# Six two-tensor operations of every mixer made by GpSimd instead of VectorE

## The diff under test

Six operations of each mixer move from VectorE's program to GpSimd's: the recurrence input `XC*TR` (slot 18), the gated output `GATE*TI` (slot 21), and the sums `asum` (23), `csum` (24), `cqs` (25) and `cqs2` (36). Their operands, slots and signals stay. Two get a wait more, for results of VectorE that were in order by themselves before. In slot 21 the gated output stands ahead of GpSimd's copy of the recurrence state.

```diff
@@ vector_program, mixer
-                if sl == 18:
-                    dve.wait_ge(s.sqe, k + 1)
-                    dve.tensor_tensor(XC, XC, TR, ALU.mult).then_inc(s.u, 1)
-                if sl == 21:
-                    dve.wait_ge(s.scan, 2 * k + 2)
-                    dve.tensor_tensor(GATE, GATE, TI, ALU.mult).then_inc(s.yy, 1)
-                if sl == 23:
-                    dve.wait_ge(s.sqa, k + 1)
-                    dve.tensor_tensor(AA[:, 0, :], AA[:, 0, :], AA[:, 1, :], ALU.add).then_inc(s.asum, 1)
-                if sl == 24:
-                    dve.wait_ge(s.tap, 62 * (k + 1))
-                    dve.tensor_tensor(XC[:, 0, :], YC[:, 0, :], YC[:, 1, :], ALU.add).then_inc(s.csum, 1)
-                if sl == 25:
-                    dve.wait_ge(s.csq, k + 1)
-                    dve.tensor_tensor(TR[:, 0, :], TR[:, 0, :], TR[:, 1, :], ALU.add).then_inc(s.cqs, 1)
-                if sl == 36:
-                    dve.wait_ge(s.csq2, k + 1)
-                    dve.tensor_tensor(TR[:, 0, :], TR[:, 0, :], TR[:, 1, :], ALU.add).then_inc(s.cqs2, 1)
@@ gpsimd_program, mixer
+                if sl == 18:
+                    pool.wait_ge(s.sqe, k + 1)
+                    pool.wait_ge(s.xi, k + 1)
+                    pool.tensor_tensor(XC, XC, TR, ALU.mult).then_inc(s.u, 1)
+                if sl == 21:
+                    pool.wait_ge(s.scan, 2 * k + 2)
+                    pool.wait_ge(s.geg, k + 1)
+                    pool.tensor_tensor(GATE, GATE, TI, ALU.mult).then_inc(s.yy, 1)
+                if sl == 23:
+                    pool.wait_ge(s.sqa, k + 1)
+                    pool.tensor_tensor(AA[:, 0, :], AA[:, 0, :], AA[:, 1, :], ALU.add).then_inc(s.asum, 1)
+                if sl == 24:
+                    pool.wait_ge(s.tap, 62 * (k + 1))
+                    pool.tensor_tensor(XC[:, 0, :], YC[:, 0, :], YC[:, 1, :], ALU.add).then_inc(s.csum, 1)
+                if sl == 25:
+                    pool.wait_ge(s.csq, k + 1)
+                    pool.tensor_tensor(TR[:, 0, :], TR[:, 0, :], TR[:, 1, :], ALU.add).then_inc(s.cqs, 1)
+                if sl == 36:
+                    pool.wait_ge(s.csq2, k + 1)
+                    pool.tensor_tensor(TR[:, 0, :], TR[:, 0, :], TR[:, 1, :], ALU.add).then_inc(s.cqs2, 1)
```

## The computation

```python
for l in range(DEPTH):
    x = x + 0.5 * rms_norm(swiglu(rms_norm(x, ffn1_pre_g[l]), ...), ffn1_post_g[l])
    proj = rms_norm(x, mix_pre_g[l]) @ w_in[l]
    # A: a, r, i from two block-diagonal gates; u is the recurrence input
    u = jnp.sqrt(-jnp.expm1(2.0 * log_a)) * (i * x)
    h_t = a_t * h_{t-1} + u_t
    y_a = jax.nn.gelu(lru_gate) * h
    y_b = sliding_window_attention_sinks(q, k, v, attn_sinks[l])
    # C: 31 taps over time, then layer norm over channels, then silu
    y_c = conformer_conv(glu_in, conv_w[l], conv_b[l], conv_ln_g[l], conv_ln_b[l])
    y = concat([rms_norm(y_a), rms_norm(y_b), rms_norm(y_c)])
    x = x + rms_norm(y @ w_out[l], mix_post_g[l])
    x = x + 0.5 * rms_norm(swiglu(rms_norm(x, ffn2_pre_g[l]), ...), ffn2_post_g[l])
```

## Baseline

| | before |
|---|---|
| time, median of 3 | 4813.81 us (4803.45 to 4861.44) |
| span of the profiled execution, slowest core | 4804.7 us |
| TensorE busy | 4521.8 us, 94% |
| VectorE busy | 3049.5 us, 63% |
| ScalarE busy | 2025.2 us, 42% |
| GpSimd busy | 501.4 us, 10% |
| TensorE in the chain that ended last | 71% |
| VectorE in that chain | 9% |

### One profiled run, no edit

How to read it: one execution, slowest core, us unless ns; L and a number is a source line. 1 busy time by engine, 2 the same in 40 slices (tenths; PEclk the granted TensorE clock), 3 DMA queues, 4 the chain that set the end, 5 groups by cost and what they waited for, 6 DMA issues and landing times.

```text
span 4804.7 us, 75826 instructions; the slowest of 8 cores (4784.6 to 4804.7 us)
## 1 busy us (share of the span) xinstructions
PE 4521.8 (94%) x22340; PEld 2049.1 (43%) x22340; DVE 3049.5 (63%) x5079; ACT 2025.2 (42%) x4273; POOL 501.4 (10%) x989
## 2 busy tenths in 40 slices
PE   4987868999999999999999999999999999999989
PEld 1433323444444444444444444444444444444434
DVE  2348564757667476675857667585766758576763
ACT  4645564544444444554433333333333333333331
POOL 0010101110011110011010011101001110100110
PEclk8999989999999999999999999999999999999999
DMA  8885677887978878897765566655556665555534
GB/s 231 285 231 189 209 226 223 251 252 227 277 229 251 238 228 256 246 274 236 242 205 171 177 178 193 171 180 167 168 181 174 195 172 175 167 169 169 161 99 161
DMA packets 594591, 988.95 MB, mean 206 GB/s; under 512 B 268200, under 2 KB 376976, under 8 KB 594192
## 3 DMA queue, kind: packets, MB, share of 16 engines
q1 hardware_dynamic: 594192, 984.10, 68.5%
HBM read 810.94 MB, written 114.29 MB: 193 GB/s over the span
## 4 chain that ended last, share of the span: by engine, by line
PE 71%; DVE 9%; issue 7%; DMA 5%; ACT 5%; SPq 2%; POOL 1%; DVEq 0%; ACTq 0%; POOLq 0%
PE ps L490 21%; PE ps L502 19%; PE ps L533 9%; PE ps L560 7%; PE ps L699 4%; PE ps L545 4%; PE ps L520 4%; DVE mf L1001 2%; DMA xnt<-xb 2%; DMA st<-ffn_w_down 1%; DMA st<-ffn_w_gu 1%; DVE t L956 1%; DVE x L979 1%; ACT fw L772 1%; PE ps L662 1%
## 5 line engine op out<-in xcount | busy, mean ns | idle before, releaser
L490 PE MATMUL ps<-xnt,fw 128*128 128x512 bf16 x5632 | 1361.0, 385 | 149.9 <-DVE t L956 99.8
L502 PE MATMUL ps<-xnt,fw 128*128 128x512 bf16 x5632 | 1338.9, 381 | 0.0
L490 PEld LDWEIGHTS ps<-xnt,fw 128*128 128x128 bf16 x5632 | 542.2, 99 | 819.3 <-issue 222.7
L956 DVE SCALAR_TENSOR_TENSOR t<-t,ps 128x512 f32<-128x512 f32 x704 | 481.4, 684 | 612.2 <-ACT t L732 611.3
L732 ACT ACTIVATE t<-ps 128x512 f32<-128x512 f32 x704 | 416.7, 595 | 1034.1 <-PE ps L490 993.3
L502 PEld LDWEIGHTS ps<-xnt,fw 128*128 128x128 bf16 x5632 | 554.0, 98 | 675.4 <-issue 18.9
L533 PE MATMUL ps<-fw,ht 128*128 128x512 bf16 x2976 | 663.4, 382 | 3.1 <-DVE t L956 3.1
L1001 DVE SCALAR_TENSOR_TENSOR mf<-cin,par,mf 128x512 f32<-128x512 bf16 x960 | 661.6, 744 | 0.0
L962 DVE TENSOR_TENSOR ht<-t,ps 128x512 bf16<-128x512 f32 x682 | 468.9, 688 | 151.4 <-PE ps L502 109.3
L533 PEld LDWEIGHTS ps<-fw,ht 128*128 128x128 bf16 x2976 | 291.6, 98 | 366.0 <-issue 29.6
L1229 POOL TENSOR_SCALAR sm<-sm 128x1 f32<-128x1 f32 x256 | 72.9, 285 | 3111.1 <-ACT xnt L800 1788.7
(11 more groups left out here) (157 smaller groups left out, 3763.8 us busy)
## 6 DMA issues: line engine op xcount, KB each, us to landing
fw<-scr_gu SPq DMA_DIRECT2D x646, 512.0 KB, 5.4
fw<-scr_dn SPq DMA_DIRECT2D x290, 512.0 KB, 4.3
st<-ffn_w_gu SPq DMA_DIRECT2D x160, 512.0 KB, 8.0
st<-ffn_w_down SPq DMA_DIRECT2D x76, 512.0 KB, 8.1
scr_gu<-st SPq DMA_DIRECT2D x52, 512.0 KB, 6.3
mw<-scr_w SPq DMA_DIRECT2D x48, 512.0 KB, 3.8
scr_gu<-fw SPq DMA_DIRECT2D x36, 512.0 KB, 6.6
x<-x SPq DMA_DIRECT2D x32, 512.0 KB, 9.8
```

What stands on the lines that cost most here:

```text
L490: ins = pe.matmul(bank(bg), w[:, kc * 256 + (j % 2) * 128:kc * 256 + (j % 2) * 128 + 128], xnt[:, kc, :], start=kc == 0, stop=kc == 7)
L502: ins = pe.matmul(bank(bg + 1), w[:, kc * 256 + (j % 2) * 128:kc * 256 + (j % 2) * 128 + 128], xnt[:, kc, :], start=kc == 0, stop=kc == 7)
L956: dve.scalar_tensor_tensor(tt, tt, 1.0, bank(fbank(f) + 2 * (j % 2)), ALU.add, ALU.mult).then_inc(s.q, 1)
```

## A guess before measuring

The prediction took VectorE to set the pace, only just, where the change acts. Lockouts of 2.6 us per mixer, 40 us in sixteen, stood against at most some 50 us of recoverable waits; forecast 4845 us, range 4795 to 4905.

## Timing with the edit

The edit cost 1.3% of the run time.

The changed kernel takes 1.0127 times as long as the kernel before, with a 95% interval of 1.0108 to 1.0146. On 4813.81 us that is 61 us more, about 4875 us. The profiled execution spans 4875.6 us against 4804.7 us, 70.9 us more. (Executions in which the cores of one die ran at a lower granted clock through a large part of the run are left out of all ratios, and where no other was left only the cores of the other die are read.)

A forecast was written before the change was run, and what follows sets the result against it.

The forecast's parts named there:

- VectorE sets the pace where the change acts: In each mixer VectorE runs convolution taps back to back with the moved operations, so it sets the pace, only just.
- The operations are long on GpSimd, 2 to 3 us for the wide ones: On GpSimd, 1024 columns were put at 1.6 us with one input, 2 to 3 us with two.
- The engines shut each other out: GpSimd and VectorE lock each other out of shared ports: 2.6 us lost per mixer, 40 us in sixteen.
- The scan must wait for the recurrence input: At the scan in each mixer, VectorE waits for GpSimd's recurrence input: 1 us lost for this wide operation.
- The gated output costs 1 us, because VectorE is shut out for its 2.3 us: At the gated output, the wide operation on GpSimd costs VectorE 2.3 us rather than 1.22: 1 us lost per mixer.
- Each of two narrow sums that fall among taps costs 0.3 us: Two of the four narrow operations fall among VectorE's taps in each mixer, losing about 0.3 us each.
- Some 50 us of waits can come back: TensorE's waits for VectorE, at gate products and down evictions, cap the gain: about 33 us in eleven mixers, some 50 in all.
- The other side: the engines hardly meet, 4785 us: Opposing case: recurrence input ready before the scan; 10.3 us and part of 22.5 us of waits return, about 4785 us.

## Review

### Why the prediction was right, and where it was off

The forecast was slower by some 31 us, to 4845 us, within 4795 to 4905 us; measured are 61 us more, about 4875 us. The direction holds, and the two engines do shut each other out. Which of them loses by it at the gated output was forecast the wrong way round, and two terms were too small. The terms add up to some 40 us and the forecast is 31 us above the kernel before; nothing accounts for the difference. That the measured time lies within the range says little for the sum, as the range reaches from 19 us faster to 91 us slower.

The main cause of the measured time: in the thirteen steady passes the gated output on GpSimd is shut out by VectorE's convolution taps and takes 5.97 us for 2.35 us. GpSimd works in order, and behind the multiply stands a root, one column wide, for which VectorE's scaling of the next rows waits. So VectorE's second pair of down evictions comes late, and TensorE waits some 3.70 us for them instead of 0.23 us and then mostly runs at the lower clock. With this one multiply back on VectorE the cores took 3 to 11 us more than in the kernel before, where the change costs 71 us in its profile.

- *VectorE sets the pace where the change acts.* Right. TensorE's waits for the down evictions grew from 17.4 to 57.5 us, 40 of the 70.9 us of the profile.
- *The operations are long on GpSimd, 2 to 3 us for the wide ones.* Right: 2.35 us with no tap beside them, and 1.27 us for the narrow one that runs alone.
- *The engines shut each other out.* Right, both ways. A multiply on GpSimd made a row scaling 2.76 us for 0.75 us. Beside six taps a multiply took 5.97 us, and with VectorE held still for it the same multiply took 2.35 us in all sixteen mixers. The Trainium skill, page SBUF — State Buffer, section "Who interferes with whom", says that VectorE with two SBUF inputs, or in a mode that uses two ports, contends with a GpSimd operation that reads SBUF; these rows agree, down to the pair of down evictions, which read PSUM and began in their time beside the multiply.
- *The scan must wait for the recurrence input.* Wrong. The scan never waited (0.0 us of idle time before it). The cost came one step earlier, at the row scaling. Its size, 1 us, was right: with the gated output back on VectorE and the recurrence input still on GpSimd, TensorE's wait for the first pair of down evictions was 1.42 us for 0.56 us.
- *The gated output costs 1 us, because VectorE is shut out for its 2.3 us.* Mis-sized, and by the wrong way: this is the step that failed. VectorE's six taps ran on in 4.04 us and it was the multiply that waited. The cost lay in the queue behind it, where VectorE stood 2.28 us for the root. With the root put ahead of the multiply and of the small copy behind it, and nothing else changed, the ratio to the kernel before fell from 1.0127 to 1.0067.
- *Each of two narrow sums that fall among taps costs 0.3 us.* Mis-sized. The sum of squares of the gated output alone made the row scaling 1.09 us longer; with it back on VectorE the kernel took about 24 us less, part of it clock.
- *The clock.* No term of the sum. The second half of the down product lost mostly 1.7 us by it, in 10 of 13 steady passes on core 5. The loss is not the sum of its parts, with the clock as one reason: the gated output alone on GpSimd 29 to 35 us, the other five operations alone 3 to 11 us, all six 61 us.
- *Some 50 us of waits can come back.* The waits at the gate products did not shrink, 23.8 us for 22.5 us.
- *The other side: the engines hardly meet, 4785 us.* The recurrence input was ready in time, as that case says, but the gated output met six taps in every steady pass.

### What to carry to other kernels

An operation moved to an idle engine is to be priced by what it meets there: what else uses the same ports at that moment, and which results for the busy engine stand behind it in the idle engine's queue. In this kernel a GpSimd multiply that reads SBUF took, in thirteen of sixteen passes, as long as the rest of a run of six two-input VectorE operations and its own time together. So price it for that case, try it where VectorE reads PSUM or waits, and put short results that others wait for ahead of it. And look at the longest single wait of TensorE as well as at the sum: here one wait of 3.70 us was mostly followed by a slow stretch, and one of 0.23 us was not. Holding VectorE still for the multiply made it short and yet gained nothing (4880 us), because the stand fell into the one wait that was left, 4.15 us.

### What the hardware showed that was not expected

VectorE let GpSimd in between two taps in some passes and not in others. In the thirteen steady passes the multiply waited through six taps (4.04 us). In the other three it began 0.29 us into a run of taps as well, took 2.64 us, and it was the second tap that waited (2.83 us for 0.75 us). The short sum of squares, too, got in among taps where VectorE had been held still for the multiply, and where the root was put ahead of it: one tap then took 1.75 us. In the kernel before, the copy of two columns started 0.13 us after the scan and took 3.02 us in twelve passes, until three taps and the gated output on VectorE had ended, and 0.54 and 0.56 us in the first two, though taps ran beside it. The one-column roots of GpSimd passed beside taps at 0.86 us for 0.57 us. One thing differs in the rows ahead of the multiply of the changed kernel and of the copy of the kernel before, on all eight cores. Where they were shut out, VectorE had made a row scaling since GpSimd's last operation, and where they got in, it had not. With the root put ahead of the multiply, eight operations were shut out without that. So what decides it is not shown.

The clock did not follow from the length of the wait alone. In the changed kernel, with waits of mostly 3.5 to 3.8 us, it fell in 10 to 12 of the 13 steady passes of a core. With waits of 2.60 us (the sum of squares back on VectorE) it fell in 3 to 6, and with 2.15 us (the root ahead of the multiply) in 2 to 7, so the shorter of the two was no safer. Behind 0.23 us in the kernel before it held, and behind 4.15 us and more (VectorE held still) it fell every time. What else decides it stays open.
